# Prompt values computed by tokens inside each head pair's attention turn, four key staging buffers, one weight block moved behind the HGRN barrier

**Profiler page.** How to read it: one execution, slowest core, us unless ns; L and a number is a source line. 1 busy time by engine, 2 the same in 40 slices (tenths; PEclk the granted TensorE clock), 3 DMA queues, 4 the chain that set the end, 5 groups by cost and what they waited for, 6 DMA issues and landing times.

```text
span 1306.5 us, 20645 instructions; the slowest of 8 cores (1277.6 to 1306.5 us)
## 1 busy us (share of the span) xinstructions
PE 988.0 (76%) x6621; PEld 474.0 (36%) x6621; DVE 891.4 (68%) x1425; ACT 861.2 (66%) x1254; POOL 94.5 (7%) x113
## 2 busy tenths in 40 slices
PE   0368978587685668888888858996588888787597
PEld 0233434343343324444444423452233333333243
DVE  2446668888788722446354446764789999987997
ACT  4577878698797734464465634554888889889143
POOL 0100000001001041212010100001000000000000
PEclk9999989798788779899899989997899999999799
DMA  8960030303003065767531497774122210011978
GB/s 280 252 127 6 9 34 10 36 2 38 9 4 39 2 117 70 76 83 85 64 60 19 67 224 167 246 264 65 12 20 21 21 18 3 5 33 19 286 259 290
DMA packets 114136, 112.37 MB, mean 86 GB/s; under 512 B 69040, under 2 KB 91760, under 8 KB 113520
## 3 DMA queue, kind: packets, MB, share of 16 engines
q0 software_dynamic: 80432, 29.89, 21.4%
q1 hardware_dynamic: 33600, 81.16, 19.6%
HBM read 116.77 MB, written 24.15 MB: 108 GB/s over the span
## 4 chain that ended last, share of the span: by engine, by line
PE 44%; DVE 18%; ACT 14%; issue 12%; DMA 9%; POOLq 1%; DVEq 1%; POOL 1%; ACTq 0%; SPq 0%
PE psum L626 12%; PE psum L810 9%; PE psum L914 9%; DVE phase L1338 8%; DVE phase L1330 5%; DMA phase<-w_mod 3%; PE psum L678 3%; DVE phase L1341 3%; PE psum L954 2%; DMA phase<-xall 2%; ACT phase L1296 2%; ACT phase L1121 2%; PE psum L963 2%; DMA o_k<-phase 2%; DMA persist<-w_mod 1%
## 5 line engine op out<-in xcount | busy, mean ns | idle before, releaser
L626 PE MATMUL psum<-persist 128*128 128x512 bf16 x1280 | 320.7, 403 | 60.3 <-ACT phase L1279 25.7
L1330 DVE TENSOR_TENSOR phase<-psum,phase 128x512 f32<-128x512 f32 (+4 forms) x220 | 148.9, 695 | 137.8 <-ACT phase L1204 58.1
L626 PEld LDWEIGHTS psum<-persist 128*128 128x128 bf16 x1280 | 126.9, 103 | 233.4 <-issue 113.5
L810 PE MATMUL psum<-persist 128*128 128x512 bf16 x640 | 158.0, 397 | 28.0 <-POOLq L1960 10.4
L914 PE MATMUL psum<-phase,persist 128*128 128x512 bf16 x640 | 144.9, 385 | 3.1 <-DVE phase L1330 2.9
L1338 DVE SCALAR_TENSOR_TENSOR phase<-phase,psum 128x128 f32<-128x128 f32 x304 | 105.2, 346 | 36.9 <-PE psum L714 6.0
L1010 ACT ACTIVATE phase<-phase 128x1024 bf16<-128x1024 f32 x60 | 63.2, 1054 | 88.0 <-DVE phase L1330 79.5
L1338 DVE SCALAR_TENSOR_TENSOR phase<-psum,persist,phase 128x256 bf16<-128x256 f32 (+4 forms) x131 | 107.9, 862 | 11.1 <-ACT phase L1087 4.0
L1338 DVE SCALAR_TENSOR_TENSOR phase<-phase 128x512 bf16<-128x512 f32 (+3 forms) x84 | 97.3, 1183 | 22.6 <-ACT phase L1271 18.2
L1186 ACT ACTIVATE phase<-phase 128x768 bf16<-128x768 f32 (+1 forms) x64 | 50.0, 788 | 80.7 <-DVE phase L1330 78.4
L810 PEld LDWEIGHTS psum<-persist 128*128 128x128 bf16 x640 | 61.0, 101 | 106.5 <-issue 49.5
(11 more groups left out here) (147 smaller groups left out, 1440.7 us busy)
## 6 DMA issues: line engine op xcount, KB each, us to landing
phase<-xall SPq DMA_DIRECT2D x20, 1024.0 KB, 13.9
xres<-phase SPq DMA_DIRECT2D x10, 1024.0 KB, 9.5
phase<-xres SPq DMA_DIRECT2D x10, 1024.0 KB, 15.7
y_all<-phase SPq DMA_DIRECT2D x10, 1024.0 KB, 8.5
phase<-w_mod SPq DMA_DIRECT2D x8, 1024.0 KB, 17.2
persist<-w_in_e POOLq DMA_DIRECT2D x32, 256.0 KB, 8.0
persist<-w_mod POOLq DMA_DIRECT2D x11, 512.0 KB, 8.2
phase<-pm SPq DMA_DIRECT2D x4, 1280.0 KB, 8.2
```

The costliest lines, as they stand in the source:

```text
L626: ins = pe.matmul(out, lhsT=w[:, k, c0:c0 + n], rhs=rhs_of(k), start=k == 0, stop=k == 7)
L810: ins = pe.matmul(bk, lhsT=w[:, k, c0:c0 + 128], rhs=hT_all[:, k, t0:t0 + 512], start=k == 0, stop=k == 7)
L1330: return dve.tensor_tensor(out=out, in0=in0, in1=in1, op=op)
```

**Starting point.**

| what | value |
|---|---|
| time, median of 3 runs | 1320.01 us (1306.2 to 1351.62) |
| profiled execution, its time | 1308.02 us |
| its span on the slowest core (core 1) | 1306.5 us |
| spans of the eight cores | 1277.6 to 1306.5 us |
| PE / DVE / ACT / POOL busy | 76% / 68% / 66% / 7% |
| DMA, mean of the span | 86 GB/s |

**Task.**

```python
# even layer, per request; prompts are 16 x 256 tokens (2 per core), latents 8 x 2048 (1 per core)
def even_mixer(h, w_in, w_out, lb, out_gain, rel_bias, s0, ctx_kv):
    parts = jnp.split(h @ w_in, np.cumsum(EVEN_SPLITS)[:-1].tolist(), axis=-1)
    q_a, z_f, z_b, v_a, g_a, q_b, k_b, v_b, g_b = parts
    o_a, s_fin = hgrn2_bidirectional(q_a, z_f, z_b, v_a, lb, s0)
    o_a = merge_heads(rmsnorm(o_a, out_gain[None, :, None, :])).astype(h.dtype)
    qh, kh, vh = (split_heads(t, H_B) for t in (q_b, k_b, v_b))
    if ctx_kv is None:                       # prompts
        o_b = context_attention(qh, kh, vh)  # softmax(q k / 8) v, 8 heads of 64
    else:                                    # latents: 8x16 window + 256 cached context keys
        o_b = neighbourhood_attention(qh, kh, vh, ctx_kv[0], ctx_kv[1], rel_bias)
    y = jnp.concatenate([o_a * jax.nn.silu(g_a), merge_heads(o_b) * jax.nn.silu(g_b)], axis=-1)
    return y @ w_out, s_fin, kh, vh
...
# odd layer: projection, depthwise conv, bidirectional RG-LRU, gate, output projection
# returned: y_prompt, y_sample, final HGRN states, the prompts' keys kh and values vh, final RG-LRU states
```

**Modification.** The values of the prompts of a head pair are computed by tokens, once, in a turn NV: for each of four tiles of 128 tokens, eight matmuls of 128 columns. ScalarE copies them to a staging buffer in fp32; from there VectorE writes the bf16 values for attention, and SyncE stores the values to o_v. The turns T and V of the prompts, the value turns N and the weight block ("kv", 1) are gone. The four remaining turns N (keys) have a staging buffer each. The second attention weight block is loaded after the barrier instead of ahead of it, and the weight blocks behind it move up by one.

```diff
         use(("at", hp), len(plan), len(plan), we, [(c0 + hp * 128, 128, j * 128) for j, c0 in enumerate((2560, 3072, 3584, 4096))])
-    use(("kv", 0), len(plan), len(plan), we, [(3072, 512, 0)])
-    use(("kv", 1), len(plan), len(plan), we, [(3584, 512, 0)])
+    use(("kv",), len(plan), len(plan), we, [(3072, 512, 0)])
...
             L.num = LA.f32(512)
-            L.stage = [LA.f32(512) for _ in range(2)]
+            L.stage = [LA.f32(512) for _ in range(4)]
             L.silub = LA.bf16(16).rearrange("p (k c) -> p k c", c=2)
-            L.grow = [L.stage[0][:, 256 * n:256 * (n + 1)] for n in range(2)]
+            L.grow = [L.stage[1][:, 256 * n:256 * (n + 1)] for n in range(2)]
...
-        first = [("Q", 0, 4), ("K", 0, 4), ("T", 0, 4), ("Q", 0, 0), ("K", 0, 0), ("V", 0, 4), ("T", 0, 0), ("KC", 0), ("K", 0, 1), ("V", 0, 0), ("T", 0, 1)]
+        first = [("Q", 0, 4), ("K", 0, 4), ("NV", 0), ("Q", 0, 0), ("K", 0, 0), ("T", 0, 0), ("KC", 0), ("K", 0, 1), ("V", 0, 0), ("T", 0, 1)]
...
                 G, Q, K, T, V = ([(w, hp + 1, b) for b in range(5)] for w in "GQKTV")
-                rows += [([own], [Q[4]]), ([K[4]], [T[4]]), ([Q[0]], [K[0]]), ([V[4]], [T[0]]), ([("KC", hp + 1)], [K[1]]), ([V[0]], [T[1]]),
+                rows += [([own], [Q[4]]), ([K[4]], [("NV", hp + 1)]), ([Q[0]], [K[0]]), ([], [T[0]]), ([("KC", hp + 1)], [K[1]]), ([V[0]], [T[1]]),
                          ([], G), ([], []), ([V[1]], [])]
             else:
-                N = [("N", w, i) for w in range(2) for i in range(4)]
-                rows += [([own], [])] + [([], [n]) for n in N]
+                rows += [([own], [])] + [([], [("N", i)]) for i in range(4)] + [([], [])] * 4
...
@@ -779,9 +777,8 @@
                 if x[0] == "V":
                     hp, b = x[1:]
                     q.wait_ge(*sg["at_taken_act"].at(("T", hp, b)))
-                    for t in range(8 if b < 4 else 4):
-                        cols = slice(128 * t, 128 * (t + 1)) if b == 4 else band(t // 4, t % 4)
-                        ins = pe.transpose(out=bk.bitcast(BF16)[:, t * 128:(t + 1) * 128], in_=at_vtbuf(L, hp, b)[:, cols], identity=ident_b)
+                    for t in range(8):
+                        ins = pe.transpose(out=bk.bitcast(BF16)[:, t * 128:(t + 1) * 128], in_=at_vtbuf(L, hp, b)[:, band(t // 4, t % 4)], identity=ident_b)
...
-                wid = ("kv", x[1]) if x[0] == "N" else ("at", x[1])
+                wid = ("kv",) if x[0] == "N" else ("at", x[1])
...
                 if x[0] == "N":
-                    t0 = 2048 + 128 * x[2]
+                    t0 = 2048 + 128 * x[1]
                     for k in range(8):
                         ins = pe.matmul(bk, lhsT=hT_all[:, k, t0:t0 + 128], rhs=w[:, k, :], start=k == 0, stop=k == 7)
+                elif x[0] == "NV":
+                    for i in range(4):
+                        t0 = 2048 + 128 * i
+                        for k in range(8):
+                            ins = pe.matmul(bk[:, 128 * i:128 * (i + 1)], lhsT=hT_all[:, k, t0:t0 + 128], rhs=w[:, k, 256:384], start=k == 0, stop=k == 7)
...
-                    q.wait_ge(*sg["at_taken_dve"].at(("V", hp, 4)))
+                    q.wait_ge(*sg["at_taken_dve"].at(("NV", hp)))
...
-                    VT, bk = at_vtbuf(L, hp, b), at_xbank(x)
-                    if b < 4:
-                        VT, bk = VT.rearrange("p (a c r) -> p a c r", a=2, r=4), by_columns(bk)
+                    VT, bk = at_vtbuf(L, hp, b).rearrange("p (a c r) -> p a c r", a=2, r=4), by_columns(at_xbank(x))
...
+                elif x[0] == "NV":
+                    if x[1] >= 1:
+                        q.wait_ge(*sg["o_v"].at(x[1] - 1))
+                        q.wait_ge(*sg["at_taken_dve"].at(("NV", x[1] - 1)))
+                    q.wait_ge(*sg["at_x"].at(x))
+                    act.activation(out=L.stage[0], in_=at_xbank(x), func=AF.Copy).then_inc(*sg["at_taken_act"].up(x))
                 elif x[0] == "N":
-                    n = 4 * x[1] + x[2]
-                    if n == 0:
+                    if x[1] == 0:
+                        q.wait_ge(*sg["o_v"].at(3))
+                        q.wait_ge(*sg["at_taken_dve"].at(("NV", 3)))
+                    if x[1] == 1:
                         for slot in range(2):
                             q.wait_ge(*sg[f"gate_out{slot}"].at(AT_GATES[6 + slot]))
-                    if n >= 2:
-                        q.wait_ge(*sg[f"okv{n % 2}"].at((p, n - 2)))
                     q.wait_ge(*sg["at_x"].at(x))
-                    act.activation(out=L.stage[n % 2], in_=at_xbank(x), func=AF.Copy).then_inc(*sg["at_taken_act"].up(x))
+                    act.activation(out=L.stage[x[1]], in_=at_xbank(x), func=AF.Copy).then_inc(*sg["at_taken_act"].up(x))
...
                     dve.tensor_copy(out=L.KcT[hp % 2], in_=bk.bitcast(BF16)[:, 0:256]).then_inc(*sg["at_taken_dve"].up(x))
-                elif x[0] == "V":
-                    hp, b = x[1:]
-                    n = 8 if b < 4 else 4
-                    q.wait_ge(*sg["at_ones"].at("V"))
+                elif x[0] in ("V", "NV"):
+                    hp, b = x[1], x[2] if x[0] == "V" else 4
+                    q.wait_ge(*sg["at_ones"].at("V" if b < 4 else "P"))
                     if hp >= 1:
                         q.wait_ge(*sg["at_pv"].at((at_vfree(hp - 1, b), 1)))
-                    q.wait_ge(*sg["at_x"].at(x))
+                    q.wait_ge(*(sg["at_x"] if b < 4 else sg["at_taken_act"]).at(x))
                     dst = L.Vp if b == 4 else L.Vb[:, 2 * b:2 * b + 2].rearrange("p a j h m -> p (a j) h m")
                     dst = dst.rearrange("p n h m -> p n (h m)").rearrange("p n (s d) -> p n s d", d=64)[:, :, 0:4:3, :]
-                    dve.tensor_copy(out=dst, in_=bk.bitcast(BF16)[:, 0:128 * n].rearrange("p (n s d) -> p n s d", s=2, d=64)).then_inc(*sg["at_taken_dve"].up(x))
+                    src = L.stage[0] if b == 4 else bk.bitcast(BF16)
+                    dve.tensor_copy(out=dst, in_=src.rearrange("p (n s d) -> p n s d", s=2, d=64)).then_inc(*sg["at_taken_dve"].up(x))
...
+            pool.memset(L.Vp, 1.0).then_inc(*sg["at_ones"].up("P"))
             pool.memset(L.Vc[0], 1.0).then_inc(*sg["at_ones"].up(0))
             pool.memset(L.Vc[1], 1.0).then_inc(*sg["at_ones"].up(1))
             cached(0)
...
                 q.wait_ge(*sg["at_x"].at(("Q", hp, 3)))
-                load_w(worder[[("at", 2), ("at", 3), ("kv", 0), ("kv", 1)][hp]])
-
-            pool.memset(L.Vp, 1.0)
+                load_w(worder[[("at", 2), ("at", 3), ("kv",), ("rg", 0)][hp]])
+
             pool.memset(L.Vb, 1.0).then_inc(*sg["at_ones"].up("V"))
             cached(1)
-            modulation(0, 1, 2, 3)
+            modulation(0, 1, 2)
+            load_w(worder["at", 1])
+            modulation(3)
             weights(0)
...
-            q.wait_ge(*sg["at_x"].at(("N", 0, 3)))
-            load_w(worder["rg", 0])
-            q.wait_ge(*sg["at_x"].at(("N", 1, 3)))
+            q.wait_ge(*sg["at_x"].at(("N", 3)))
             load_w(worder["rg", 1])
...
-            for hp in range(2):
-                q.wait_ge(*hg_last_use(2 + hp))
-                load_w(worder["at", hp])
+            q.wait_ge(*hg_last_use(2))
+            load_w(worder["at", 0])
...
-            while nextw[0] < len(wuses) and (nextw[0] < 2 or wuses[nextw[0] - 2][2] < p) and p >= 1:
+            while p >= 1 and ph[0] != "attn" and nextw[0] < len(wuses) and (nextw[0] < 2 or wuses[nextw[0] - 2][2] < p):
...
+            def values(hp):
+                q.wait_ge(*sg["at_taken_act"].at(("NV", hp)))
+                for i in range(4):
+                    dst = o_v[i // 2, 2 * hp:2 * hp + 2, 128 * (i % 2):128 * (i % 2 + 1), :]
+                    src = L.stage[0][:, 128 * i:128 * (i + 1)]
+                    sp.dma_start(out=dst.rearrange("h t d -> t h d"), in_=src.rearrange("p (h d) -> p h d", h=2)).then_inc(*sg["o_v"].up(hp, 16))
+
             table(1)
+            values(0)
             for g in range(4):
                 gate_out(g)
                 gate_row(g + 2)
+            values(1)
             table(2)
             for g in range(4, 8):
                 gate_out(g)
                 if g + 2 < 8:
                     gate_row(g + 2)
+            values(2)
             table(3)
+            values(3)
             q.wait_ge(*sg["at_pv"].at((at_step(3, "P", 0), 1)))
...
-            for n in range(8):
-                which, i = n // 4, n % 4
-                if n == 6:
-                    q.wait_ge(*sg["at_s"].at((51, 1)))
-                    load_gate(sp, 0, 1, "gate_bare")
-                    q.wait_ge(*sg["at_add"].at((51, 1)))
-                    first_x(0)
-                q.wait_ge(*sg["at_taken_act"].at(("N", which, i)))
-                sp.dma_start(out=(o_k, o_v)[which][i // 2, :, (i % 2) * 128:(i % 2 + 1) * 128, :].rearrange("h t d -> t h d"),
```

(16 more changed lines are left out.)

**After the run.** The edit saved 1.5% of the run time.

The changed kernel takes 1287.8 us (median of 4 runs, 1284.4 to 1289.86); the kernel before, with one run more than above, 1314.4 us (1306.2 to 1351.62). Some executions of a kernel run with a lower granted clock on one die or on both and take several per cent longer; all ratios, and all times from here on, leave them out, which makes it 1307.5 us before. The ratio of the two is 0.985, 95% interval 0.980 to 0.989.

A forecast was written before the change was run, and what follows sets the result against it. Attention was taken as bound by TensorE, busy in most of it, its chain setting the end. Gains of 6 + 9 + 6 + 2 less 1 make 22 us; from 1310 us this gives 1288 us, range 1272 to 1306 us.

The forecast's parts named there:

- The wait for the key store: Tail of attention: four staging buffers remove ScalarE's 13.30 us wait; 9 us gained, as only TensorE's 8.74 us stop counts.
- The value products: Tail's token projection: 32 of 64 full-width matmuls go, some 11 us on TensorE, of which 6 us counted as gain.
- the two groups that the forecast read: Tail before the change: two of the last four groups of eight matmuls, taking 3.60 and 1.89 us.
- The barrier, held by GpSimd's queue behind a weight load: Between HGRN and attention: loading that block after the barrier lets TensorE start about 6 us earlier.
- The start of the output projection: Loads of x after the tail: one competing weight block fewer takes perhaps 2 us off VectorE's 3.43 us wait.
- The added products by tokens: Head pairs: prompt values in 32 matmuls of 128 columns cost no more than 1 us over four pairs.
- The forecast's price of a turn: Head pairs: 2.4 us for 32 matmuls of 128 columns, from eight in 0.61 us, against 1.89 + 0.3 before.
- The strongest rival, a late landing of the moved weight block: Second pair: TensorE waits some 25 us; with 10 us lost by x loads, 1323 us; slower by over 2%: 0.03.

**Why the prediction was right, and where it was not.**

The forecast was 1288 us (1272 to 1306), 22 us or 1.7% under the kernel before; 1287.8 us was measured, 1.5% under it. The total is right, the sum behind it only in part.

The main cause of the gain is the store wait in the tail of attention. Before, ScalarE could not evict the third group of key products until the first key store had left its staging buffer; such waits cost it 9.6 to 14.4 us on every core, 9.6 to 13.3 of them at one eviction, and TensorE stopped for 4.9 to 8.7 us behind it. Without that wait the tail (from the gate row's load to the first load of x) went from 46.1 to 37.0 us in the mean of the cores, 9.1 of the 16.3 us that the mean span gained. With two staging buffers put back alone the wait and 5.5 us of the tail came back; with four buffers in the old kernel alone the tail shortened by 5.2 us and the ratio was 0.994.

Point by point:

- **The wait for the key store, forecast at 9 us for four staging buffers: right in size, for a reason wider than the forecast gave.** Four buffers in the old kernel bring 5.2 us, because eight stores still catch up with them (a wait of 4.5 to 6.2 us on four cores). The remaining 3.9 us came only with the value stores gone from the tail, so that each key store has a buffer to itself. In the old kernel with four buffers the tail is 3.4 us longer on the cores where the wait is 4.4 us longer; by that slope the 3.4 us of waiting that it keeps in the mean are some 2.6 of the 3.9 us (an estimate). What makes up the other 1.3 no run separated.
- **The value products, forecast at 6 us: this step failed.** Of the 10.8 us that their four groups take on TensorE, the forecast counted 6 as lying on the path. With four groups of eight products added back to the last four steps, on data already there, the tail stayed at 37.0 us in the mean, and cores with an equally quick first group lost 0.2 to 0.5 us; another 0.6 us lies between the first load of x and VectorE's last write. That is about 1 us, not 6; 2.1 us more far behind the tail, where the code is the same, are not shown to come from the groups. The changed kernel's own timeline has three steps with products in 13.2 us and three without in 13.0: TensorE waits 3.5 us for VectorE in the first three and 7.7 us for VectorE and ScalarE in the others, so the products run largely in time that it would have waited. Products are not off the path everywhere: the chain that ended last still has key groups in 13.5% of the slowest core's tail. And of the two groups that the forecast read, the one of 3.60 us in place of 1.89 stands behind TensorE's 8.74 us stop for the store, at the lower of its two clock levels (1.2 GHz); its extra 1.7 us may belong to that stop, which the forecast had counted already, but no run shows it. A second slow one, of 3.37 us, stands behind a stop of 2.00 us that VectorE ended.
- **The barrier, held by GpSimd's queue behind a weight load, forecast at 6 us: right mechanism, oversized.** The mean idle time between VectorE's last HGRN instruction and TensorE's first of attention went from 5.0 to 0.4 us; the 5.9 us that the forecast read were the slowest core's. With the load put ahead of the barrier again it was 3.2 us, as in the old kernel with four buffers, where nothing at the barrier differs from the kernel before. So this term is worth 3 to 5 us, and attention gave none of it back.
- **The start of the output projection, forecast at 2 us off VectorE's wait for x: right in size, not by that wait alone.** From VectorE's last write of attention to the end of ScalarE's sum of squares for the sixth norm tile it fell from 27.8 to 25.6 us in the mean; it is 25.8 us in the two kernels that put back only the two buffers or only the early load, and 27.5 us in the old kernel with four buffers. So it belongs to the values' move. But VectorE's waits for x in that stretch fell only from 2.5 to 1.7 us in the mean, and on the slowest core the first one is 3.15 us where it was 3.43. Whether the missing weight block or the missing stores did it was not tried.
- **The added products by tokens, forecast at 1 us lost: not contradicted.** The stretch over the pairs grew by 1.1 us, from 261.7 to 262.8, but kernels with the same code there have 261.6 to 262.8, so the loss is not told from the spread. The forecast's price of a turn was high: 32 products of 128 columns take 1.95 us and not 2.4, where eight of 512 take 1.89.
- **The strongest rival, a late landing of the moved weight block, did not come.** No core shows a wait of TensorE for it in the stretch over the pairs. The slowest core has one wait of TensorE for a load there, 3.3 us for a modulation block, where the kernel before has one of 6.2 us on its slowest core.

Added up as measured: 4.6 + 9.1 + 0.6 + 2.2 - 1.1 = 15.4 us, and 16.3 in the mean span; 0.7 of the 0.9 us between them lies in the last 474 us, where the code is the same. The timed gain is 1307.5 - 1287.8 = 19.7 us, more than the mean span's because the slowest core, which the time is taken from, gained 18.2 us in the profiled executions. The forecast landed on 1288 by luck: it started at 1310, 2.5 us above the comparable runs of the kernel before, and took off 22, which is 2.3 too much. Its wide range would have covered the miss of 5 us in the products as well.

That the key store lands so late is seen on the slowest core before the change. SyncE's issues there, the eight loads of output weights and then the four key stores (start of the first, us from there to the end of the last):

```profile
748.40 7.11 SPq L610 DMA_DIRECT2D persist<-w_out_e  x8
757.58 24.49 SPq L2047 DMA_DIRECT2D o_k<-phase  x4
```

The slowest of the key stores takes 20.2 us to land, which from 757.58 us is where ScalarE's wait ends (777.90), while the fastest of the eight stores takes 2.6. The Trainium skill, "DMA: Bandwidth & Descriptors", section "Queues, rings and completion order", says that on each DMA engine descriptors are consumed in ring order; by that rule a store waits behind the loads that the same engine issued before it. The trace agrees, but it does not show how much of the 20.2 us the order makes, as GpSimd's own loads move 3.75 MB beside SyncE's 8.12 between 735 and 805 us. A store issued ahead of the weights was not tried.

**What to carry to other kernels.**

Before counting an operation as time saved, look at the same steps where it is absent: if their length is nearly the same (13.2 against 13.0 us here), it ran in gaps, and its removal gives back little. A staging buffer's wait depends on two things, the number of buffers and what the store queues behind; count the stores in flight until the first lands, since too few buffers only shorten the wait and move it to a later turn. When one run puts an operation back, compare cores in the same condition and not only the mean. And keep loads out of the last microseconds before a barrier on an engine that it waits for: here GpSimd's queue held all others for 3 to 5 us in the mean after the last of them was done.

**What the runs showed of the hardware.**

- With the weight load ahead of the barrier, GpSimd issued it by 468.97 us and its queue let the barrier go 10.24 us later, with no instruction in between (core 0); on two cores of the kernel before this took 6.54 and 7.24 us. With the load behind the barrier TensorE starts 0.3 to 0.7 us after VectorE's last instruction.
- The copy of the new values from fp32 to bf16 by VectorE took 2.64 us the first time on the slowest core (2.6 to 4.2 by core), where the four copies have a median of 0.49 us and a shortest of 0.43. The first one runs from 485.01 to 487.65 us, beside GpSimd's memset that ends at 480.40 + 6.97 = 487.37. The Trainium skill, "GPSIMD Engine Reference", section "1. Specifications", says that GpSimd shares its interfaces to the on-chip memory with VectorE, with contention for VectorE's instructions in a 2-port mode or with two inputs from there. The trace agrees in time: the copy ends 0.3 us after the memset. The profile shows no engine waiting for it.
- Eight products of 512 columns take 1.89 us, and up to 3.6 us in some groups behind a stop of TensorE; these are its two clock levels, 2.4 and 1.2 GHz. Not every such group is slow: on the slowest core of the changed kernel one behind a stop of 2.28 us took 3.62 us and one behind 2.07 us took 1.89.
- The granted clock of the tail was 0.71 to 0.74 with the wait for the store put back, 0.79 to 0.82 in the changed kernel and 0.86 to 0.91 with the extra products on data at hand: with more products in it TensorE ran more of the tail at the upper level. So it was with the steps' own products on the slowest core: 24 products of L876 in 0.87 us between key products, in up to 1.46 us without them. The small cost of the added products is therefore a net one: what they take and what the steps' own products gain by the clock were not told apart.
